# One block of a diffusion backbone on eight cores: early small loads, another order of tiles 8 to 11, identity products ahead of the raw ones, and a piece of z moved ahead

**Trace summary.** One profiled execution on the slowest core, in us unless ns is written; L12 is line 12 of the kernel. 1 busy time (PEld: TensorE's weight loads), 2 busy tenths in 40 slices (PEclk: granted clock), 3 DMA queues, 4 the chain that ended last, 5 costly groups with the idle time before them and its releaser, 6 DMA issues.

```text
span 812.8 us, 15025 instructions; the slowest of 8 cores (811.2 to 812.8 us)
## 1 busy us (share of the span) xinstructions
PE 779.5 (96%) x4688; PEld 426.3 (52%) x4688; DVE 450.7 (55%) x784; ACT 414.2 (51%) x887; POOL 331.9 (41%) x419
## 2 busy tenths in 40 slices
PE   2689999999999999999999999999999999999996
PEld 2347656666676667555544455544444444444443
DVE  3358987877787788754434679931111111111676
ACT  6867777587768766876546653221111111111444
POOL 4012797635671676256512376624243412211000
PEclk9999999999999999999999999999999999999999
DMA  8999358254127223661186060013244213310696
GB/s 229 167 203 211 54 87 134 40 74 71 27 51 94 40 43 52 104 105 27 14 139 147 0 98 7 2 27 64 67 104 97 58 27 52 52 52 1 193 301 232
DMA packets 50077, 72.14 MB, mean 89 GB/s; under 512 B 36560, under 2 KB 36688, under 8 KB 48592
## 3 DMA queue, kind: packets, MB, share of 16 engines
q0 software_dynamic: 5760, 29.62, 22.6%
q1 hardware_dynamic: 44096, 41.29, 20.4%
q10 hardware_dynamic: 144, 0.26, 0.1%
HBM read 84.00 MB, written 8.40 MB: 114 GB/s over the span
## 4 chain that ended last, share of the span: by engine, by line
PE 89%; DMA 7%; ACT 1%; issue 1%; POOL 1%; SPq 0%; DVE 0%; ACTq 0%; POOLq 0%; DVEq 0%
PE ps L379 60%; PE ps L599 10%; PE ps L763 7%; PE ps L644 5%; DMA sb_wm<-wm 5%; DMA sb_xs<-x 3%; PE ps L661 2%; PE ps L679 2%; PE ps L729 2%; PE ps L864 1%; ACT sb_junk L914 1%; POOL sb_wm L1721 0%; PE ps L529 0%; ACT sb_hcT L973 0%; SPq L1931 0%
## 5 line engine op out<-in xcount | busy, mean ns | idle before, releaser
L1683 DVE TENSOR_TENSOR sb_sga<-ps,sb_sga 128x512 f32<-128x512 f32 x32 | 22.1, 692 | 179.1 <-ACT sb_sgb L1270 179.1
L379 PE MATMUL ps<-sb_hxT,sb_w4s 128*128 128x512 bf16 x512 | 115.7, 379 | 0.0
L1269 ACT ACTIVATE sb_sga<-ps 128x512 f32<-128x512 f32 x32 | 19.1, 597 | 179.2 <-PE ps L379 179.2
L1913 POOL TENSOR_TENSOR sb_mT<-sb_sga,sb_sgb 128x512 bf16<-128x512 f32 x32 | 40.5, 1264 | 159.2 <-DVE sb_sgb L1684 159.2
L599 PE MATMUL ps<-sb_hxT,sb_wh 128*128 128x512 bf16 x384 | 89.7, 379 | 0.0
L379 PEld LDWEIGHTS ps<-sb_hxT,sb_w4s 128*128 128x128 bf16 x512 | 50.1, 98 | 60.2
L1763 POOL TENSOR_TENSOR sb_qfb<-sb_q,sb_qdec 128x256 bf16<-128x256 bf16 x64 | 43.0, 672 | 66.6 <-DVE sb_kS L1465 44.6
L1421 DVE TENSOR_TENSOR sb_rtmp<-ps,sb_rope 128x512 f32<-128x512 f32 x108 | 68.6, 684 | 0.9 <-POOL sb_k L1729 0.4
L1729 POOL TENSOR_TENSOR sb_k<-sb_rtmp 128x512 bf16<-128x512 f32 x32 | 40.9, 1297 | 61.9 <-DVE sb_rtmp L1418 31.2
L379 PE MATMUL ps<-sb_hxT,sb_wZ 128*128 128x512 bf16 x256 | 60.5, 379 | 0.0
L379 PE MATMUL ps<-sb_yaT,sb_w4s 128*128 128x512 bf16 x256 | 60.5, 379 | 0.0
(11 more groups left out here) (193 smaller groups left out, 1441.5 us busy)
## 6 DMA issues: line engine op xcount, KB each, us to landing
sb_xs<-x SPq DMA_DIRECT2D x32, 512.0 KB, 7.3
sb_wh<-wh POOLq DMA_DIRECT2D x16, 512.0 KB, 9.2
sb_w4s<-w POOLq DMA_DIRECT2D x8, 1024.0 KB, 10.3
y<-sb_xs SPq DMA_DIRECT2D x15, 512.0 KB, 4.2
sb_wm<-wm POOLq DMA_DIRECT2D x12, 512.0 KB, 15.6
sb_wst<-wout SPq DMA_DIRECT2D x8, 512.0 KB, 8.5
sb_wU<-wB POOLq DMA_DIRECT2D x1, 2048.0 KB, 16.2
sb_wV<-wB POOLq DMA_DIRECT2D x1, 2048.0 KB, 16.4
```

What stands on the lines that cost most here:

```text
L379: last = pe.matmul(out, l, r, start=(i == 0), stop=(i == len(pairs) - 1))
L1913: pool.tensor_tensor(out=mT[:, dtile, tb * 512:(tb + 1) * 512], in0=sga[n % 2][:], in1=sgb[n % 2][:], op=ALU.add).then_inc(m_done.sem, 1)
```

**Starting point.**

- median of 3 runs: 816.42 us (815.54 to 973.25)
- profiled execution, time: 813.95 us
- profiled execution, span of the slowest core: 812.8 us
- PE busy: 779.5 us (96%)
- VectorE (DVE) busy: 450.7 us (55%)
- ScalarE (ACT) busy: 414.2 us (51%)
- GpSimd (POOL) busy: 331.9 us (41%)
- PE busy from 0 to 10, 10 to 20, 20 to 30 us: 0.00, 5.29, 3.37 us
- PE busy from 46 to 65, 65 to 79.6 us: 16.64 of 19.00, 13.70 of 14.60 us
- PE busy from 92 to 112, 112 to 150 us: 19.58 of 20.00, 37.74 of 38.00 us

**Task.**

```python
h  = rms_norm(x, g) * (1 + sc) + sh      # x: 2048 x 1024; sc, sh, gt = silu(c) @ w_mod + b_mod
hc = rms_norm(ctx, g) * (1 + sc_c) + sh_c            # 256 context rows
q, k, v, z_a, u, v_g, z_b, g_a, g_b = split(h @ w_in)   # nine parts of 1024 columns
q, k = axial_rope(q), axial_rope(k)      # 4 heads of 256
s_f, s_b = context_states(hc @ w_k, hc @ w_v)
y_a = head_group_norm(retention forward + retention backward) * silu(z_a)   # chunks of 128
y_b = chunk_spatial_gating(u, v_g) * silu(z_b)
merged = sigmoid(g_a) * (y_a @ w_proj_a) + sigmoid(g_b) * (y_b @ w_proj_b)
out = rms_norm(x + gt * (merged @ w_out), final_g)
```

**Patch.** The loads of `cT` and `colv` are issued by ScalarE and no longer by SP ahead of x. Twelve products with the identity are added ahead of the first modulation group, and eight behind it; nothing reads their result. The transposes of tiles 8 to 11 and VectorE's work on them are ordered anew. A fifth raw z product (half 0 of block 2) is made in the start phase from the unshifted rows of `hxT`, copied to `zst4`, and leaves the fills of the backward scan of head 0; the half-groups of head 1 follow two earlier, from chunk 5 on, and in head 0's forward scan they run five ahead where they ran three ahead.

```diff
--- before.py
+++ after.py
@@ -318,7 +319,7 @@
     cst_mm = ev("cst_mm", [(h, r) for h in heads for r in (1, 0)])
     s0_done = ev("s0_done", [(h, r) for h in heads for r in (1, 0)])
     z_mm = ev("z_mm", [(h, t) for h in heads for t in range(8)])
-    z_out = ev("z_out", [(h, t) for h in heads for t in range(8)])
+    z_out = ev("z_out", [(0, t) for t in (0, 1, 2, 3, 5, 6, 7, 4)] + [(h, t) for h in range(1, H) for t in range(8)])
     kb_out = ev("kb_out", [(h, b) for h in heads for b in (3, 2, 1, 0)])
     kf_out = ev("kf_out", hb)
     kvb_mm = ev("kvb_mm", [(h, c) for h, c in down if c > 0])
@@ -394,7 +395,7 @@
 
     def zraw_bank(n):
 
-        return (3, 6, 2, 6)[n]
+        return (3, 6, 2, 6, 6)[n]
 
     def v_bank(h, b):
         return (6, 0, 6, 0)[b] if h == 0 else 0
@@ -481,6 +482,11 @@
                 last.then_inc(qk_mm.sem, 1)
         pe.matmul(ps[6][:], wkq[:, 0, kt, 0:128], xnT[:, kt, 512:1024], start=(kt == 0), stop=(kt == 7))
 
+    def pe_warm(pe, n):
+
+        for _ in range(n):
+            pe.matmul(ps[6][:], ident[:], xnT[:, 0, 0:512], start=True, stop=True)
+
     def pe_q1(pe):
 
         pe.wait_ge(raw_out.sem, raw_out["q0lo"])
@@ -488,14 +494,17 @@
 
     def pe_zraw(pe, t):
 
-        dt, tb = divmod(t, 2)
+        dt, tb = divmod(t, 2) if t < 4 else (0, 2)
         if t == 0:
             pe.wait_ge(ab_done.sem, ab_done["wz"])
         if t < 3:
             pe.wait_ge(raw_out.sem, raw_out[("q0hi", "q1lo", "q1hi")[t]])
+        elif t == 3:
+            pe.wait_ge(xn_done.sem, xn_done[9])
         else:
-            pe.wait_ge(xn_done.sem, xn_done[9])
-        group(pe, ps[zraw_bank(t)][:], [(wz[:, kt, dt * 128:(dt + 1) * 128], xnT[:, kt, tb * 512:(tb + 1) * 512])
+            pe.wait_ge(raw_out.sem, raw_out["z3"])
+        rows = xnT if t < 4 else hxT
+        group(pe, ps[zraw_bank(t)][:], [(wz[:, kt, dt * 128:(dt + 1) * 128], rows[:, kt, tb * 512:(tb + 1) * 512])
                                         for kt in range(8)]).then_inc(z_mm.sem, 1)
 
     def pe_k2(pe, half):
@@ -539,7 +548,7 @@
             pe_hx(pe, 2, 1)
         for j in halves:
             if b == 0 and j == 0:
-                pe.wait_ge(raw_out.sem, raw_out["z3"])
+                pe.wait_ge(raw_out.sem, raw_out["z4"])
             elif b == 0:
                 pe.wait_ge(ab_done.sem, ab_done["bias"])
             elif b == 1 and j == 0:
@@ -695,7 +704,11 @@
         fill(pe, h, 1, 1)
         for c in range(NT - 1, 0, -1):
             pe_kvb(pe, h, c)
-            if c >= 4:
+            if h == 0 and c < 6:
+                pe_part(pe, 1, 5 - c)
+            elif h == 0:
+                pe_fill0(pe, (2, 3, 5, 6, 7)[(NT - 1 - c) // 2], (NT - 1 - c) % 2)
+            elif c >= 4:
                 fill(pe, h, 2 + (NT - 1 - c) // 2, (NT - 1 - c) % 2)
             elif h < H - 1:
                 pe_part(pe, h + 1, 3 - c)
@@ -768,7 +781,10 @@
     def pe_start(pe):
         for t in range(8):
             pe_xtk(pe, t)
+        pe.wait_ge(xn_done.sem, xn_done[6])
+        pe_warm(pe, 12)
         pe_mod(pe, 0)
+        pe_warm(pe, 8)
         pe_first(pe, 0)
         for j in range(1, 4):
             pe_mod(pe, j)
@@ -776,19 +792,20 @@
             pe_first(pe, 2 * j)
         pe_first(pe, 7)
         pe_q1(pe)
-        for t in range(3):
-            pe_zraw(pe, t)
+        pe_zraw(pe, 0)
+        pe_zraw(pe, 1)
+        pe_xtk(pe, 8)
+        pe_zraw(pe, 2)
         pe_mod(pe, 4)
-        pe_xtk(pe, 8)
-        pe_xtk(pe, 9)
+        for t in range(9, 12):
+            pe_xtk(pe, t)
+        pe_zraw(pe, 3)
         pe_mod(pe, 5)
-        pe_xtk(pe, 10)
-        pe_xtk(pe, 11)
-        pe_zraw(pe, 3)
+        pe_k2(pe, 0)
         pe_mod(pe, 6)
-        pe_k2(pe, 0)
+        pe_k2(pe, 1)
+        pe_zraw(pe, 4)
         pe_mod(pe, 7)
-        pe_k2(pe, 1)
         pe_bias(pe)
         for b in range(3):
             pe_v0(pe, b)
@@ -807,10 +824,9 @@
         pe_scores(pe, h, b)
         for c in range(4 * b, 4 * b + 4):
             pe_kvf(pe, h, c)
-            for p in range(3):
-                pe_part(pe, h + 1, 3 + 3 * c + p)
-            if c == NT - 1:
-                pe_part(pe, h + 1, 51)
+            ahead = 5 if h == 0 else 3
+            for p in range(3 if c < NT - 1 else 52 - ahead - 3 * c):
+                pe_part(pe, h + 1, ahead + 3 * c + p)
             if h == 0 and b == 2:
                 pe_mod(pe, c)
             pe_o(pe, h, c)
@@ -934,7 +950,8 @@
     def act_raw_z(act, n):
 
         act.wait_ge(z_mm.sem, z_mm[0, n])
-        act.activation(out=zst[:, n, :], in_=ps[zraw_bank(n)][:], func=AF.Copy).then_inc(raw_out.sem, 1)
+        dst = zst[:, n, :] if n < 4 else zst4[:]
+        act.activation(out=dst, in_=ps[zraw_bank(n)][:], func=AF.Copy).then_inc(raw_out.sem, 1)
 
     def act_bias_q1(act):
 
@@ -954,7 +971,7 @@
     def act_rows2(act, kt):
 
         if kt == 3:
-            act.wait_ge(qk_mm.sem, qk_mm[0, 2, "k"])
+            act.wait_ge(z_mm.sem, z_mm[0, 4])
         act.activation(out=hxT[:, kt, 1024:1536], in_=hxT[:, kt, 1024:1536], func=AF.Identity,
                        scale=acol[:, 0, kt:kt + 1], bias=bcol[:, 0, kt:kt + 1]).then_inc(hxa_done.sem, 1)
 
@@ -1016,11 +1033,12 @@
 
     def act_z0(act, zn):
 
-        if zn < 4:
-            dt, tb = divmod(zn, 2)
+        if zn < 5:
+            dt, tb = divmod(zn, 2) if zn < 4 else (0, 2)
             act.wait_ge(ab_done.sem, ab_done["bias"])
             act.wait_ge(raw_out.sem, raw_out[f"z{zn}"])
-            act.activation(out=yaT[:, dt, tb * 512:(tb + 1) * 512], in_=zst[:, zn, :], func=AF.Silu,
+            src = zst[:, zn, :] if zn < 4 else zst4[:]
+            act.activation(out=yaT[:, dt, tb * 512:(tb + 1) * 512], in_=src, func=AF.Silu,
                            bias=kqz[:, 4 + dt:5 + dt]).then_inc(z_out.sem, 1)
         else:
             dt, tb = zn // 2 - 2, 2 + zn % 2
@@ -1104,6 +1122,8 @@
                        func=AF.Copy).then_inc(rope_set.sem, 1)
 
     def act_start(act):
+        act.dma_start(out=cT[:], in_=cT_d).then_inc(d_cT.sem, 16)
+        act.dma_start(out=colv[:], in_=colv_d).then_inc(d_colv.sem, 16)
         act.wait_ge(d_cT.sem, d_cT[0])
         act.activation(out=sc[:], in_=cT[:], func=AF.Silu).then_inc(sc_done.sem, 1)
         act.wait_ge(ss_set.sem, ss_set[0])
@@ -1134,6 +1154,7 @@
         act_rows(act, 3)
         act_raw_z(act, 3)
         act_rows(act, 5)
+        act_raw_z(act, 4)
         act_rows(act, 7)
         act_rows2(act, 3)
         act_rows2(act, 7)
@@ -1178,7 +1199,8 @@
             if c >= 12:
                 act_z(act, h, 14 - c)
             elif c % 2 == 1 and c >= 3:
-                act_z(act, h, 2 + (NT - 3 - c) // 2)
+                n = 2 + (NT - 3 - c) // 2
+                act_z(act, h, (3, 5, 6, 7, 4)[n - 3] if h == 0 else n)
             if c == 2:
                 act_kf(act, h, 0)
 
@@ -1363,7 +1385,7 @@
     def dve_rows2(dve, kt):
 
         if kt == 0:
-            dve.wait_ge(qk_mm.sem, qk_mm[0, 2, "k"])
+            dve.wait_ge(z_mm.sem, z_mm[0, 4])
         dve.tensor_scalar(out=hxT[:, kt, 1024:1536], in0=hxT[:, kt, 1024:1536], scalar1=acol[:, 0, kt:kt + 1],
                           scalar2=bcol[:, 0, kt:kt + 1], op0=ALU.mult, op1=ALU.add).then_inc(hxd_done.sem, 1)
 
@@ -1492,6 +1514,8 @@
 
     def dve_pt(dve, h, b):
         dve.wait_ge(sc_mm.sem, sc_mm[h, b])
+        if h == 0 and b == 0:
+            dve.wait_ge(z_out.sem, z_out[0, 4])
         if b >= 2:
             dve.wait_ge(o_mm.sem, o_mm[h, 4 * b - 5])
         elif h > 0:
@@ -1516,7 +1540,7 @@
     def dve_ya(dve, h, b):
         toks = slice(b * 512, (b + 1) * 512)
         col = 54 if h < H - 1 else 32
-        dve.wait_ge(z_out.sem, z_out[h, 7])
+        dve.wait_ge(z_out.sem, z_out[h, 7 if h > 0 else 4])
         dve.wait_ge(d_yT[b % 2].sem, d_yT[b % 2][h, b])
         for dt in range(2):
             ft = 2 * h + dt
@@ -1543,16 +1567,15 @@
         dve_wz(dve)
         dve_xb(dve, 8)
         dve_xb(dve, 9)
-        dve_shift(dve, 4)
-        dve_rows(dve, 0)
+        dve_xn(dve, 8)
         dve_xb(dve, 10)
         dve_xb(dve, 11)
-        dve_xn(dve, 8)
-        dve_xn(dve, 9)
+        dve_shift(dve, 4)
+        for t in range(9, 12):
+            dve_xn(dve, t)
+        dve_rows(dve, 0)
         dve_shift(dve, 5)
         dve_rows(dve, 2)
-        for t in range(10, 12):
-            dve_xn(dve, t)
         dve_shift(dve, 6)
         dve_rows(dve, 4)
         dve_shift(dve, 7)
@@ -1949,8 +1972,6 @@
                                in_=ynb[b % 2][:].rearrange("p a b c -> p (a b c)")).then_inc(d_yT[b % 2].sem, 16)
 
     def sp_start(sp):
-        sp.dma_start(out=cT[:], in_=cT_d).then_inc(d_cT.sem, 16)
-        sp.dma_start(out=colv[:], in_=colv_d).then_inc(d_colv.sem, 16)
         for t in range(8):
             sp_x(sp, t)
         sp.dma_start(out=ropec[:], in_=ropec_d).then_inc(d_rope.sem, 16)
```

(3 more changed lines are left out.)

**Forecast.** PE was taken to bound the kernel (96% busy). The terms -0.8 - 1.7 + 2.3 + 1.5 gave +1.3 us, taken as +0.6 for VectorE sliding ahead: 817.0 us forecast, range 813.3 to 819.0.

**Outcome.** New time over old: 1.0077, so slower.

The changed kernel takes 821.92 us (median of 7 runs) against 816.12 us before: the ratio is 1.0077, with a 95% interval of 1.0062 to 1.0093. It is slower by 5.8 us, within 2% but outside the predicted range of 813.3 to 819.0.

What follows compares the result with a forecast made beforehand.

Steps and rivals of the forecast that it cites:

- the start phase: Before block 3's key product: it comes 0.8 us earlier; early z lies in slack, partly paid by about 0.9 us waiting.
- the early loads: Start of the kernel: moving two small loads off SP starts x loads about 0.9 us earlier, with 0.8 us expected.
- the size of the forward scan's waits: Head 0's forward scan: v products wait for k's rotary products, 2.3 us over four blocks; the context product waits 1.5 us.
- the wait for the last shift: Start phase, directly ahead of the bias products: about 0.9 us of waiting, partly paying for the early half of z.
- the identity products: Around the first modulation group: they fill PE's idle time and save about 1.4 us of slow products, not kept in full.
- The early z: Eight products, 1.73 us, move from head 0's backward scan into start-phase slack; counted as -1.7 us in the sum.
- The last step: End of the sum: +1.3 us taken as +0.6, the loss in part offset if VectorE's work slides ahead.
- The way to slower that it named: Backward scan: weights of head 1's q land after its first part asks for them; 3 us more, 820.0 us; no chance given.

**Why the prediction was wrong.**

**The main cause.** The change made the kernel 5.8 us slower (821.92 us against 816.12, ratio 1.0077) in two separate places on the path of the tensor engine (PE). Averaged over the cores, PE reached head 0's backward scan 2.2 us later than before, and needed 3.7 us more from there to head 1's. The larger one is the forward scan of head 0, where running the next head's half-groups five ahead instead of three makes PE wait six times for VectorE and ScalarE; with the lead alone put back, the ratio is 1.0022. The other is a new order in the start phase: the fifth z group (8 products of 512 columns), then the last shift group (sixteen products of 2 columns, the last piece of the modulation), then the 48 one-column products of the bias. This order leaves PE a stretch of little work, and the clock then falls on six of eight cores. With the shift group alone put ahead of the z group, the ratio is 1.0039. With both put back it is 0.9985: the two, about 4.5 and 3.1 us, each uncertain by 1.5 to 1.8 us, account for the whole loss and for the gain of the early loads that they hid. The steps of the prediction that failed are the start phase, where it counted 0.8 us to the good and nothing for a slower clock or a stall, and the size of the forward scan's waits, with the 0.7 us that it took off its own sum.

**The forward scan: right mechanism, size too small.** The prediction said that the product of the next head's v would come before the end of the rotary products of k in each of four blocks, and the context product before the last rotary product, 2.3 + 1.5 = 3.8 us in all. The changed kernel shows these five waits, with 3.8 us in total. What was missed is a sixth: at the start of block 1, PE waits 0.8 to 1.0 us for ScalarE to copy v of block 0 out of its bank. Each wait also costs about 0.16 us more than its row says. A row's idle time is counted from the end of the product before, while without a wait the next product starts ahead of that end: a pair of products that starts at 121.76 us is followed 0.22 us later elsewhere, here by 0.98 us, and the row gives 0.60 us of the 0.76. In all the stretch from head 0's first forward state product to head 1's first backward one went from 61.9 to 65.6 us though it holds 1.7 us less work, which makes 5.4 us of loss against 4.6 to 4.8 us of waits. The prediction's terms, 3.8 us of waits less the 1.7 us of work, make 2.1 us, and 3.7 us was measured. With the lead back at three from chunk 1 on, the stretch was 61.5 us.

**The start phase: wrong.** The prediction expected the key product of block 3 0.8 us earlier, since the extra z products would lie in slack ahead of it and the wait for the last shift, foreseen at 0.9 us and measured at 0.86, would be paid from there. On average over the cores it came 2.5 us later: the 96 products of v for blocks 0 to 2 (the v products, below), which stand ahead of it, began 0.4 us later, and took 12.8 us instead of 10.6. With the last shift group put ahead of the fifth z group it came at 78.3 us, 0.9 us earlier than the 79.2 us of before, so the 0.8 us were there to be had. Two things were not foreseen.

- *The clock.* Before the change, 8 products of 512 columns ran between the last shift group and the 48 one-column bias products. After it, PE did the last shift group, waited 0.86 us and did the bias products, and then the granted clock fell from full speed (2.4 GHz) to half (1.2 GHz) on six of eight cores, in the midst of the v products: 96 of them took 12.1 to 12.3 us instead of 10.6 on the cores without the stall below. With the z group behind the shift group, the clock stayed at 1.00 on all cores. Without the identity products it fell on six cores again, and so it did with only the lead put back. That the order lets the clock fall is shown; whether it was the wait or the tiny products on either side of it is not, and two cores of each of these three kernels kept their clock. The fall behind a stretch of little work agrees with the Trainium skill, "TensorE: Matmul & The Clock Gate", "Part 1: The HAM clock gate", by which the gate follows how busy PE has been lately. The prediction priced the waiting and not what follows it.
- *Instructions.* On four of eight cores PE stood still for 1.0 to 2.7 us behind the 33rd v product, with no releaser. Without the twenty identity products, no core stalls there. On each of the four, one packet of instructions is recorded 2.3 to 2.8 us before PE goes on, at a time when the DMA engines are full. The Trainium skill, "Runtime: NRT & Kernel Launch", "Instruction fetch mechanics", has each engine's instructions fetched in blocks of 16 KiB while it runs and calls the cost of a boundary mostly hidden; the record here, 0.66 MB in 40 packets, is of that size, and if this packet is the cause, its cost was not hidden. That this packet is the cause is inferred from its time and from the stall's going with the instruction count; no run moved it alone.

Both delays also make the cores unequal, as the fall and the stall strike some and not others (spans of 815.8 to 821.1 us where they were 811.2 to 812.8), and the slowest core is what is timed. Once both places are repaired, stall and identity products together no longer matter: the ratio is 0.9985 with stall and identity products and 0.9983 without either, with intervals of 0.1% to either side. What the stall cost in the changed kernel was not measured by itself: the changed kernel without the identity products has a ratio of 1.0062 (1.0045 to 1.0079), which overlaps the 1.0077 (1.0062 to 1.0093) of the whole change.

**The early loads: right.** The prediction gave them 0.8 us. The kernel before with only `cT` and `colv` moved to ScalarE takes 813.94 us against 814.60, ratio 0.9986 (0.9976 to 0.9996), a gain of 0.3 to 2.0 us.

**The early z: a gain in work, not in time.** The prediction counted 1.7 us for its 8 products as if what left the scans would leave the end too. With the best lead tried, the forward stretch is 61.5 against 61.9 us: 0.4 us of the 1.7 is left, and two to three short waits for copies and rotary products stand in chunks 0 to 2, where the kernel before has none.

**The identity products: right that the clock is won, and that the gain doesn't reach the end.** Six scaled products took 1.46 us instead of five 2.34 us, and from the first modulation group to the separate product of q PE needed 16.3 us on average instead of 17.6, close to the 1.4 us foreseen. Yet removing the identity products from the repaired kernel changed nothing (0.9983 against 0.9985). The stall went with them, so a small gain and a small cost may cancel there.

**The last step.** The prediction's own sum was +1.3 us. It then took off 0.7 us on the ground that VectorE's work might slide ahead, which no row supported, and the measured waits show that nothing of the kind happened. The way to slower that it named, late weights for head 1's q, did not occur either: PE shows no wait for them. The 820.0 us that it gave for this way also lay outside its own range.

**What to carry to other kernels.**

When work is taken out of an interleaved stage, everything behind it moves forward against the engines that feed it; check each moved piece against the end of its feeder, and let it run ahead only in the stage that had the hole. A wait of under 1 us on the tensor engine must be priced with what follows: if it lies beside tiny products, a group of full-width products should be kept between them, or the clock may fall and cost more than the wait. A change to the start phase is to be judged by the start of the first stage that all engines join, on all cores, and not by how early its own products run.

**What the runs showed of the hardware that was not expected.**

- The granted clock fell to 0.50 on six of eight cores after about 2.9 us (64.94 to 67.84 us on core 2) that held only sixteen 2-column products, a wait of 0.85 us and forty-eight 1-column products. The same products with eight of 512 columns between the 2-column and the 1-column products left it at 1.00 on all eight cores.
- The order alone doesn't fix it. With it the clock fell on 18 of 24 cores in three kernels; in the five others it stayed at 1.00 on all cores from 60 to 78 us. In the kernel with only the loads moved, it fell on one core at about 56 us, behind a wait of 1.75 us between a group of transposes and a group of 2-column products; eight products of 512 columns then took 3.46 us instead of 1.89. That core ended no later than the others (811.1 us).
- An unexplained wait ("issue") of 0.3 to 2.7 us stood behind the same product, the 33rd of the v products, in four runs of kernels with the identity products, on 3 to 7 of 8 cores each, and on none in the four kernels without them. The DMA share around it was about 1.0. A full DMA alone doesn't bring it, as in the kernel before a packet of instructions stood at 65.5 to 69.3 us, at a share of 0.9 to 1.0, without a stall.
- A row of waiting on PE undercounts its price, by about 0.16 us each: six waits of 4.6 to 4.8 us in sum lengthened the stretch by 5.4 us.
- Two loads of 8 and 40 KB, issued by another engine, brought the first modulation group forward by 0.9 us, the backward scans by 0.8 us and the kernel's end by 0.14%, though DMA was busy from the first microseconds on.
